# A third latent gate piece in the last RWKV scan stage, and every second rotary step of the latent stage without a fill

**Profile.** How to read it: one execution, slowest core, us unless ns; L and a number is a source line. 1 busy time by engine, 2 the same in 40 slices (tenths; PEclk the granted TensorE clock), 3 DMA queues, 4 the chain that set the end, 5 groups by cost and what they waited for, 6 DMA issues and landing times. The chain is left out here.

```text
span 4986.7 us, 75926 instructions
## 1 busy us (share of the span) xinstructions
PE 4462.7 (89%) x29584; PEld 3065.1 (61%) x29584; DVE 2222.8 (45%) x4666; ACT 1620.2 (32%) x3854; POOL 715.8 (14%) x938
## 2 busy tenths in 40 slices
PE   6898898878989989999969998887799899899999
PEld 2556656556756667777425566565567566577774
DVE  2355655245534463434223556551455344625342
ACT  2333333345533341212023332233355333412110
POOL 0010010000000005543000100100000000155430
PEclk9999999999999999999989999998999999999999
DMA  5000110210011103232240101102100121132322
GB/s 212 26 12 26 29 15 16 86 48 20 16 53 65 63 24 128 93 106 77 76 170 26 14 25 29 17 21 80 50 18 16 51 77 55 35 120 85 112 80 68
DMA packets 150452, 291.40 MB, mean 58 GB/s; under 512 B 53268, under 2 KB 79124, under 8 KB 144742
## 3 DMA queue, kind: packets, MB, share of 16 engines
q1 hardware_dynamic: 149976, 281.75, 17.8%
q10 hardware_dynamic: 112, 4.72, 0.3%
HBM read 239.08 MB, written 52.06 MB: 58 GB/s over the span
## 5 line engine op out<-in xcount | busy, mean ns | idle before, releaser
L1010 PE MATMUL banks<-hT,w_piece 128*128 128x384 f32 x1536 | 557.7, 506 | 2.3 <-ACT raw L1114 2.1
L2179 PE MATMUL banks<-hT,w_piece 128*128 128x384 f32 x1152 | 389.4, 493 | 17.4 <-DMA w_piece<-in_w_cols 16.0
L1010 PEld LDWEIGHTS banks<-hT,w_piece 128*128 128x128 f32 x1536 | 286.0, 197 | 175.4 <-issue 21.9
L2179 PEld LDWEIGHTS banks<-hT,w_piece 128*128 128x128 f32 x1152 | 216.5, 192 | 171.8 <-issue 20.5
L2468 PE MATMUL banks<-hT,w_gate 128*128 128x288 f32 x1152 | 301.0, 412 | 17.6 <-DMA w_gate<-in_w_cols 17.6
L2468 PEld LDWEIGHTS banks<-hT,w_gate 128*128 128x128 f32 x1152 | 223.0, 194 | 80.3 <-DMA w_gate<-in_w_cols 18.2
L2525 PE MATMUL banks<-hT,mergedT 128*128 128x512 f32 x576 | 247.5, 593 | 0.0
L1952 DVE SCALAR_TENSOR_TENSOR keysT<-banks,gains,rstd 64x128 f32<-64x128 f32 (+1 forms) x272 | 112.0, 412 | 260.8 <-ACT rstd L1866 258.3
L2571 DVE TENSOR_TENSOR gate_quarters<-gate_kept,banks 128x288 f32<-128x288 f32 x144 | 65.4, 454 | 329.9 <-PE banks L2468 326.9
L2534 ACT ACTIVATE gate_kept<-banks 128x288 f32<-128x288 f32 x144 | 59.1, 410 | 456.9 <-PE banks L2468 456.9
L2468 PE MATMUL banks<-h_sums,w_gate_sums 128*128 128x288 f32 x768 | 194.2, 407 | 0.1
(11 more groups left out here) (362 smaller groups left out, 9087.8 us busy)
## 6 DMA issues: line engine op xcount, KB each, us to landing
w_gate<-in_w_cols SPq DMA_DIRECT2D x96, 512.0 KB, 4.3
w_piece<-in_w_cols SPq DMA_DIRECT2D x68, 512.0 KB, 4.6
w_ada<-in_w_ada SPq DMA_DIRECT2D x12, 2048.0 KB, 10.4
w_branch<-in_w_br SPq DMA_DIRECT2D x96, 256.0 KB, 2.8
y_branch<-y_gated SPq DMA_DIRECT2D x12, 1152.0 KB
sb_cached_keysT<-in_sbkT SPq DMA_DIRECT2D x8, 1024.0 KB, 6.7
sb_cached_values<-in_sbv SPq DMA_DIRECT2D x8, 1024.0 KB, 5.2
hT<-in_w_out SPq DMA_DIRECT2D x4, 2048.0 KB, 10.3
```

The lines of the kernel that those rows point to most:

```text
L1010: last = mm(dst, w[0 if kind in ("k", "v") else 1][:, k, :], hT[:, k, c], start=(k == 0), stop=(k == KD - 1))
L2179: last = mm(ps[:, bank[n], 0:TG], w[wn % 3][:, k, :], hT[:, k, TG * g:TG * g + TG], start=(k == 0), stop=(k == KD - 1))
```

**Starting point.**

- time, median of 3 runs: 5002.68 us (4989.94 to 5006.99)
- the profiled execution's own time: 4988.4 us
- its span: 4986.7 us
- TensorE (PE) busy: 4462.7 us, 89%
- VectorE (DVE) busy: 2222.8 us, 45%
- ScalarE (ACT) busy: 1620.2 us, 32%
- GpSimd (POOL) busy: 715.8 us, 14%
- moved by DMA: 291.40 MB, mean 58 GB/s

**Reference program.**

```python
def layer(x, c, q_pos, past, P, l):
    ...
    h = rms_norm(x, P['norm_g'][l]) * (1.0 + scale) + shift
    proj = h @ P['w_in'][l]
    pr, zA, cq, ckv, kr, zB, sq, sk, sv, zC, gates = _split(proj, IN_SIZES)
    yA, S1, shift1 = rwkv7_branch(pr, shift0, S0, P, l)
    yB, ckv1, kr1 = mla_branch(cq, ckv, kr, ckv0, kr0, q_pos, k_pos, P, l)
    yC, k1, v1 = sb_branch(sq, sk, sv, k0, v0, q_pos, k_pos)
    gA, gB, gC = jnp.split(jax.nn.sigmoid(gates), 3, axis=-1)
    merged = (gA * ((yA * jax.nn.silu(zA)) @ P['w_br_rwkv'][l])
              + gB * ((yB * jax.nn.silu(zB)) @ P['w_br_mla'][l])
              + gC * ((yC * jax.nn.silu(zC)) @ P['w_br_sb'][l]))
    x = x + gate * (merged @ P['w_out'][l])
    return x, (S1, shift1, ckv1, kr1, k1, v1)
```

**Patch.** The last scan stage projects three pieces of the latent gate instead of two: nine groups, with two fill matmuls instead of one at the end of each chunk. The third piece uses the first weight buffer again, loaded when the first piece's three groups have been multiplied, and the buffer temp2, free once the RWKV gate has been made; its store is issued at the end of the stage. The first part of the latent stage projects only the fourth piece, one group in every second rotary step, with one weight buffer instead of two.

```diff
-GATE_FILL = [("g", n) for n in range(2 * NTG)]
-GATE_LEAD, GATE_MID, GATE_END = 18, 1, 1
+GATE_PIECES = 3
+GATE_FILL = [("g", n) for n in range(GATE_PIECES * NTG)]
+GATE_LEAD, GATE_MID, GATE_END = 18, 1, 2
...
                 sp.dma_start(O["wkv_s"][l, h], SN[:, :]).then_inc(state_out, 16)
+                if not prep:
+                    sp.wait_ge(fill_ready, NTG)
+                    sp.dma_start(w[0][:, :, :], A["w_cols"][l, G_ZB + 2]).then_inc(w0_loaded, 16)
...
                 sp.wait_ge(state_out, 48)
                 sp.wait_ge(y_stored, 64)
                 if not prep:
-                    sp.wait_ge(g_stored, 32)
+                    sp.wait_ge(g_made, NTG * GATE_PIECES)
+                    sp.dma_start(zg[2], t[2][:, :]).then_inc(g_stored, 16)
+                    sp.wait_ge(g_stored, 16 * GATE_PIECES)
...
+                        if kind == "g" and g == 2 * NTG:
+                            pe.wait_ge(w0_loaded, 16)
...
-                        last = mm(dst, w[g // NTG][:, k, :], hT[:, k, c], start=(k == 0), stop=(k == KD - 1))
+                        last = mm(dst, w[g // NTG % 2][:, k, :], hT[:, k, c], start=(k == 0), stop=(k == KD - 1))
...
                 if kind == "g":
+                    if g == 2 * NTG:
+                        act.wait_ge(z_gated, 1)
                     ACTE.activation(t[g // NTG][:, c], src, ACT.Sigmoid).then_inc(g_sigmoid, 1)
...
-                for h in range(2):
-                    sp.dma_start(wz[h][:, :, :], A["w_cols"][l, G_ZB + h + 2]).then_inc(wz_loaded[h], 16)
+                sp.dma_start(wz[:, :, :], A["w_cols"][l, G_ZB + 3]).then_inc(wz_loaded, 16)
...
-                for h in range(2):
-                    sp.wait_ge(z_made, NTG * (h + 1))
-                    sp.dma_start(zg[h + 2], zs[h][:, :]).then_inc(z_stored[h], 16)
+                sp.wait_ge(z_made, NTG)
+                sp.dma_start(zg[3], zs[:, :]).then_inc(z_stored, 16)
...
-                def gate(n):
-                    h, j = divmod(n, NTG)
-                    if j == 0:
-                        pe.wait_ge(wz_loaded[h], 16)
+                def gate(x):
+                    if x % 2:
+                        return
+                    n = x // 2
+                    if n == 0:
+                        pe.wait_ge(wz_loaded, 16)
                     if n >= 2:
                         pe.wait_ge(z_made, n - 1)
                     for k in range(KD):
-                        last = mm(ps[:, 6 + n % 2, 0:TG], wz[h][:, k, :], hT[:, k, cols(j)], start=(k == 0), stop=(k == KD - 1))
+                        last = mm(ps[:, 6 + n % 2, 0:TG], wz[:, k, :], hT[:, k, cols(n)], start=(k == 0), stop=(k == KD - 1))
                     last.then_inc(z_ready, 1)
```

More of the change, by code:

```diff
@@ L1309, in latent_attention @@
         cqT = ctx.enter_context(nc.sbuf_tensor("cqT", [P, 3, T], F32))
-        names = ("wa_loaded", "wb_loaded", "loaded", "cached_loaded", "wz0_loaded", "wz1_loaded", "wr_loaded", "z_ready", "z_sigmoid", "z_made", "z_stored0", "z_stored1",
+        names = ("wa_loaded", "wb_loaded", "loaded", "cached_loaded", "wz_loaded", "wr_loaded", "z_ready", "z_sigmoid", "z_made", "z_stored",
                  "projected", "copied", "rooted", "normed", "turned", "turned_read", "stored0", "stored1", "kr_stored", "kr_turned", "kr_read", "kr_done",
                  "r_raw", "r_squared", "r_summed", "r_rooted", "r_scaled", "r_turned", "r_made", "r_stored", "vec", "act_own")
-        with S.stage(*names) as (block, sb, (wa_loaded, wb_loaded, loaded, cached_loaded, wz0_loaded, wz1_loaded, wr_loaded, z_ready, z_sigmoid, z_made, z_stored0, z_stored1,
+        with S.stage(*names) as (block, sb, (wa_loaded, wb_loaded, loaded, cached_loaded, wz_loaded, wr_loaded, z_ready, z_sigmoid, z_made, z_stored,
                                              projected, copied, rooted, normed, turned, turned_read, stored0, stored1, kr_stored, kr_turned, kr_read, kr_done,
@@ L1326, in latent_attention @@
             cs = sb("cos_sin", [P, 2, T])
-            wz = [sb(f"w_z{i}", [P, KD, P]) for i in range(2)]
-            zs = [sb(f"gate{i}", [P, T]) for i in range(2)]
+            wz = sb("w_z", [P, KD, P])
+            zs = sb("gate", [P, T])
             wr = sb("w_query_rope", [P, 3, HP, 64])
@@ L1335, in latent_attention @@
             parts = ((0, QL), (QL, QL + KVL), (QL + KVL, NL))
-            wz_loaded, z_stored = (wz0_loaded, wz1_loaded), (z_stored0, z_stored1)
             rope = [(j, c) for j in range(NTG) for c in range(2)]
@@ L1366, in _ @@
                     sp.dma_start(q_rope[c], qr[c][:, :]).then_inc(r_stored, 16)
-                for i in range(2):
-                    sp.wait_ge(z_stored[i], 16)
+                sp.wait_ge(z_stored, 16)
                 sp.wait_ge(stored0, 16 * ((NT + 1) // 2))
@@ L1447, in _, with gate @@
                 own = InOrder(act, act_own)
-                def gate(n):
-                    h, j = divmod(n, NTG)
+                def gate(x):
+                    if x % 2:
+                        return
+                    n = x // 2
                     act.wait_ge(z_ready, n + 1)
-                    nc.scalar.activation(zs[h][:, cols(j)], ps[:, 6 + n % 2, 0:TG], ACT.Sigmoid).then_inc(z_sigmoid, 1)
+                    nc.scalar.activation(zs[:, cols(n)], ps[:, 6 + n % 2, 0:TG], ACT.Sigmoid).then_inc(z_sigmoid, 1)
                 def norms(i):
@@ L1493, in _, with gate @@
                 own = InOrder(dve, vec)
-                def gate(n):
-                    h, j = divmod(n, NTG)
+                def gate(x):
+                    if x % 2:
+                        return
+                    n = x // 2
                     dve.wait_ge(z_sigmoid, n + 1)
-                    V.tensor_tensor(zs[h][:, cols(j)], zs[h][:, cols(j)], ps[:, 6 + n % 2, 0:TG], ALU.mult).then_inc(z_made, 1)
+                    V.tensor_tensor(zs[:, cols(n)], zs[:, cols(n)], ps[:, 6 + n % 2, 0:TG], ALU.mult).then_inc(z_made, 1)
                 dve.wait_ge(loaded, 32)
```

**Forecast.** Scan chunks were taken as a TensorE-VectorE loop with little wait left, rotary steps as bound by VectorE's chain. Scan +16.5 and latent +2.5 made +19 us per layer, +38, cut to +35: 5038 us, range 5016 to 5056.

**After the run.** The edit cost 0.77% of the run time.

| | before | after |
|---|---|---|
| time, median of 19 runs each | 4999.69 us | 5040.66 us |
| ratio to before | | 1.0077, 95% interval 1.0065 to 1.0090 |
| span of the profiled execution | 4986.7 us | 5043.5 us |

The changed kernel is 0.8% slower, about 41 us. The profiled execution is 56.8 us longer; that is more than the medians show, and a part of it will turn out not to belong to the change.

The account below looks back on a forecast made before the run.

Parts of the forecast that it names:

- The scan stage gets slower: Last RWKV scan stage: the third gate piece, 24 more matmuls per layer, adds +16.5 us per layer.
- Chunks: Scan chunks: about 16 more fills, 11 us, half taken as hidden behind VectorE's statistics, +6 us per layer.
- Tail: Behind the last chunk's output matmul: 8 fills, whose gate product VectorE's last statistics stand behind, +5.5 us per layer.
- Store of the third piece: End of the scan stage: 590 KB store issued after the other stores have landed, stage waits for it, +5 us.
- The rotary steps do not wait for their fills: Latent stage: VectorE's query_rope, not the gate matmuls, releases the rotation; removing three fills saves perhaps 1.5 us.
- The strongest rival: Rotary steps bound by TensorE, three removed fills give back 5 us each, scan hides nearly all; about 4985 us; faster 0.05.
- The lower clock behind the unfilled steps: Latent stage: after some 5 us idle, projections take 3.95 instead of 2.10 us; about 4 us in two steps, net +2.5.
- table loads and the last step: Rotary steps of the latent stage: taking three fills away saves perhaps 1.5 us per layer.
- The cut of 3 us for a higher clock in the scan: Whole kernel: +38 us cut to +35 because a TensorE kept busier in the scan may run at a higher clock.

Follow-up runs that it names:

- scan part alone: Scan stage as in the changed kernel, latent stage as before the change, so the third piece is computed and stored twice; ratio 1.0029 to the kernel before.
- latent part alone: Latent stage as in the changed kernel, scan stage as before, third piece left out and the fourth read in its place; ratio 1.0029 to the kernel before.

**Why the prediction was right, and where its parts were not.**

The changed kernel takes 5040.66 us against 4999.69 (ratio 1.0077, interval 1.0065 to 1.0090). The prediction said 5038 us, slower. The main cause: the change takes 24 fp32 matmuls per layer from a place where they cost nothing, and where they kept TensorE at its full clock, and puts them into a stage whose end waits for some of them. By the traces the scan stage grew by 9.0 us per layer, the rotary steps by 5.5 and 3.7 us in the two layers, the latent projection by 0.9: 29 us of the 41. The direction and the mechanisms of the two stages were forecast; that the total came so close is partly luck, since a scan forecast 15 us too high made up for losses elsewhere that were forecast too small or not at all.

- **The scan stage gets slower (forecast +16.5 us per layer, measured +9.0).** With the scan part alone the kernel took 1.0029 times the time of before (1.0020 to 1.0038), and the stage grew from 64.5 to 73.4 us. The direction held; all three terms were too large. *Chunks, forecast +6, measured +2.0:* the prediction took half of 16 fills as hidden. From the first to the fifteenth chunk that was about so: 14 more fills cost 5.3 us, 0.4 each. What it did not have is the last chunk, which came 3.2 us sooner. Before, TensorE waited 3.75 us there, because VectorE's scaling stood in program order behind the product of a gate group, and that behind ScalarE's table load and sigmoid; the new division of the groups puts no product there, and the wait was 0.19 us. The prediction's largest wait was 2 us. Over all chunks TensorE's idle time fell from 13.8 to 6.5 us and the granted clock rose from 0.92 to 1.00; what the clock alone gave was not measured apart. With one fill at the end of a chunk instead of two, 16 matmuls moved behind the chunks, the chunks gained 1.5 us in the net, with the wait of 3.75 us back, and the tail lost 11.5. *Tail, forecast +5.5, measured +4.2:* the eight fills behind the last chunk took 5.38 us, and the last statistics waited for the product of their result, as the prediction read from the program order; the y gate had held the statistics for a part of that time already. *Store of the third piece, forecast +5, measured +2.8:* from the last y store's issue to the first load of the next stage the changed kernel takes 5.56 us, the kernel before 2.80, so the store, issued and waited for behind the others, adds 2.76. The forecast had taken the 4.6 us of a 512 KB load for it.
- **The rotary steps do not wait for their fills (right).** The distance from a step's sum to its rotation was 5.94 us with the fill and 5.94 without it, each time ended by VectorE's scaled query. With the latent part alone, 24 matmuls per layer fewer in the whole, the kernel took 1.0029 times the time of before (1.0012 to 1.0045), and the rotary steps 52.6 us instead of 47.2. The strongest rival, that TensorE bounds these steps and each removed fill gives back 5 us, is refuted by that.
- **The lower clock behind the unfilled steps (right in kind, too small in size: net +2.5 us forecast, +5.5 and +3.7 measured).** TensorE sat idle for 5.14 us in an unfilled step, and the rotation behind it took 1.65 us instead of 0.91, the three projections 4.03 instead of 2.10. The granted clock of the rotary steps fell from 1.00 to 0.82. Those durations are close to double; the two levels are 2.4 and 1.2 GHz. The prediction priced the projections alone (3.95 us instead of 2.10, twice) and left out the rotations: from rotation to next sum two steps lost 2.6 us each, 5.2 together. It also credited 1.5 us for table loads and the last step, of which nothing came in the net: the other four stretches of the first layer lost 0.35 us together, since the last step's rotation ran at the lower clock too. In the second layer the clock came back sooner, with 2.80 us for one of the projection groups. With TensorE made busy again in those steps, by matmuls whose results nobody reads, the steps took 46.4 us, at a granted clock of 1.00, less than before the change. That settles the clock as the cause. The Trainium skill, "TensorE: Matmul & The Clock Gate", section "HAM oscillation — how this bites in real kernels", tells of a kernel that waits between bursts of matmuls and starts each burst at the lower clock; the traces agree, with 4.03 us for projections that take 2.10.
- **The table loads.** A root behind an unfilled step needs no table load of ScalarE, 1.28 us each, and yet little came of it. One of the two filled steps behind an unfilled one went from 5.94 to 5.84 us from sum to rotation, since there the fill's end, not VectorE, now releases the rotation; the other took 6.25, its sum and the start of its fill still slowed by the lower clock. The Trainium skill, "ScalarE: Activation LUTs", section "What ACT_TABLE_LOAD costs", gives about 1283 ns for the load and 1380 ns of drain besides. The load agrees with the trace. The drain does not show, and the measurement decides: an ACTIVATE ended at 1039.57, the load began at 1039.59 and the root at 1040.88.
- **The latent projection (not in the forecast, measured +0.9 per layer).** It came with the scan part alone too; near its start the granted clock was 0.90 instead of 0.95 over 12 us. Why the clock comes back later there is open.
- **The sum.** 38 us were forecast in the two stages, cut to 35, and 29 came there. That the total met the forecast rests on a part which the prediction did not have. The unchanged attention stage behind the new latent stage took 387.5 to 391.7 us in nine of ten traced layers, and 384.0 to 384.4 us in all six behind the old one, about 11 us for two layers in the mean, because four matmuls behind a 2.02 us wait ran at the lower clock (3.75 us instead of 1.96) and their successors too. What makes the clock fall at that place is not settled; one of the ten layers was free of it. 29 and 11 are 40 of the 41 us, but the same count gives 20 us for the scan part alone and 21 for the latent part alone, where 14 were measured for each, so its closeness is not a proof. The cut of 3 us for a higher clock in the scan had its reason confirmed (0.92 to 1.00); its gain is contained in the measured +2.0 of the chunks.

**What to carry to other kernels.**

Filler work for an idle engine is to be priced by what the waiting chain needs, not by its own length: here eight matmuls cost nothing in a step whose chain took 5.94 us anyway, one cost about 0.4 us in a loop with some slack, and 0.7 us behind the loop's last pass, where an in-order engine has to finish them before the last real work. Taking hidden filler away can cost time, if it was what kept TensorE at its full clock; before removing it, look at what runs right behind the wait that it leaves. Filler also brings work for the other engines: look at what stands behind it in their programs, since moving one group's sigmoid and product here shortened a wait of TensorE from 3.75 us to 0.19. When a third part is moved into a stage, count the stage's end too: the store issued last added its whole 2.8 us here.

**What the runs showed of the hardware.**

- Work that nobody reads made the rotary steps shorter: 46.4 us with 24 throwaway matmuls per layer, 50.9 to 52.8 us without.
- The same code behind the same wait of 2.02 us ran its next four matmuls in 1.96 us at the full clock in one trace and in 3.75 us in another; the whole stage took 384 us by that, or about 390. A wait this short can be followed by either level, and which it is need not be decided by the code around it.
- The granted clock of the scan's chunks was 0.92 with one end fill before the change and 1.00 with two. TensorE was busy for 9.3 us more in them, and they grew by 2.0 us, of which a shorter wait for VectorE took a part.
- In the scan a wait of 1.66 us before the change was followed by the lower clock (the next fill matmul took 1.25 us instead of 0.86), and one of 2.48 us in the changed kernel by the full clock (two fill matmuls in 1.51 us, as elsewhere).
